# Attention units taken in pairs, with the rope products of both between their latent products

## The diff under test

The scores of units U and U+1 are issued together in the order latent(U), rope(U), rope(U+1), latent(U+1); the side work of both units follows, and then the two value products. In the second unit of a pair the rope products come first and open the accumulation. The waits are the same as before, each ahead of the first product of its unit, and ScalarE and VectorE keep their order but for the copy of `psO` (`oca`), which stands behind two exponentials of the next group rather than one.

```diff
--- before.py
+++ after.py
@@ -99,12 +99,14 @@
 def make_plan_b():
     plan = []
     side = side_plan()
-    for U in range(160):
-        plan.append(("S", U + 1))
-        plan += side.get(U, [])
-        plan.append(("unit", U))
+    for U in range(0, 160, 2):
+        plan.append(("S", U + 2))
+        for V in (U, U + 1):
+            plan += side.get(V, [])
+            plan.append(("unit", V))
         if U % 20 == 0 and U > 0:
             plan.append(("oca", U // 20 - 1))
+        plan.append(("PV", U))
     plan += [("oca", 7)]
     for U in range(160, 180):
         plan += side.get(U, [])
@@ -563,8 +565,8 @@
                               stop=True).then_inc(F_full, 1)
 
 
-            def scores(U):
-                b, pair, c = U // 40, (U // 20) % 2, U % 20
+            def scores_begin(U):
+                b = U // 40
                 if U == 0:
                     for h in range(4):
                         pe.wait_ge(*tdone(("ctk", h + 1)))
@@ -577,22 +579,37 @@
                         pe.wait_ge(F_done[i], max(v // 6 + 1 for v in TB.F.values() if v % 6 == i))
                 else:
                     pe.wait_ge(a_exp, U - 1)
-                if c == 0 and pair == 0 and b > 0:
+                if U % 40 == 0 and b > 0:
                     for h in range(4):
                         pe.wait_ge(*fdone(("q", b + 1, h)))
                     pe.wait_ge(p_qr, 2 * b + 2)
-                k0 = c * 128
+
+            def latent(U, first):
+                b, pair, k0 = U // 40, (U // 20) % 2, (U % 20) * 128
                 ps = psA[U % 2]
+                for hh in range(2):
+                    q0 = b * 2048 + (2 * pair + hh) * 512
+                    ins = pe.matmul(ps[:, hh * 512:(hh + 1) * 512], lhsT=ckvT[:, k0:k0 + 128],
+                                    rhs=QpT[:, q0:q0 + 512], start=first, stop=not first)
+                return ins
+
+            def rotary(U, first):
+                b, pair, c = U // 40, (U // 20) % 2, U % 20
+                ps, k0, r0 = psA[U % 2], c * 128, b * 1024 + pair * 512
                 Qr = QrR if c < 16 else QrU
                 for hh in range(2):
-                    q0 = b * 2048 + (2 * pair + hh) * 512
-                    pe.matmul(ps[:, hh * 512:(hh + 1) * 512], lhsT=ckvT[:, k0:k0 + 128], rhs=QpT[:, q0:q0 + 512],
-                              start=True, stop=False)
-                r0 = b * 1024 + pair * 512
-                for hh in range(2):
                     ins = pe.matmul(ps[:, hh * 512:(hh + 1) * 512], lhsT=KrT[hh * 64:hh * 64 + 64, k0:k0 + 128],
-                                    rhs=Qr[hh * 64:hh * 64 + 64, r0:r0 + 512], start=False, stop=True)
-                ins.then_inc(S_full, 1)
+                                    rhs=Qr[hh * 64:hh * 64 + 64, r0:r0 + 512], start=first, stop=not first)
+                return ins
+
+            def scores(U):
+
+                scores_begin(U)
+                latent(U, True)
+                rotary(U, False).then_inc(S_full, 1)
+                scores_begin(U + 1)
+                rotary(U + 1, True)
+                latent(U + 1, False).then_inc(S_full, 1)
 
             scores(0)
             for step in PLAN_B:
@@ -600,19 +617,20 @@
                 if kind == "S":
                     if step[1] < 160:
                         scores(step[1])
-                elif kind == "unit":
-                    U = step[1]
-                    c = U % 20
-                    pe.wait_ge(a_exp, U + 1)
-                    if U == 0:
-                        for i in (4, 5):
-                            pe.wait_ge(F_done[i], max(v // 6 + 1 for v in TB.F.values() if v % 6 == i))
-                    elif c == 0:
-                        pe.wait_ge(a_oc, U // 20)
-                    for hh in range(2):
-                        ins = pe.matmul(psO[:, hh * 512:(hh + 1) * 512], lhsT=ckv_tok[:, c * 128:(c + 1) * 128],
-                                        rhs=PT[U % 4][:, hh * 512:(hh + 1) * 512], start=(c == 0), stop=(c == 19))
-                    ins.then_inc(e_pv, 1)
+                elif kind == "PV":
+                    for U in (step[1], step[1] + 1):
+                        c = U % 20
+                        pe.wait_ge(a_exp, U + 1)
+                        if U == 0:
+                            for i in (4, 5):
+                                pe.wait_ge(F_done[i], max(v // 6 + 1 for v in TB.F.values() if v % 6 == i))
+                        elif c == 0:
+                            pe.wait_ge(a_oc, U // 20)
+                        for hh in range(2):
+                            ins = pe.matmul(psO[:, hh * 512:(hh + 1) * 512], lhsT=ckv_tok[:, c * 128:(c + 1) * 128],
+                                            rhs=PT[U % 4][:, hh * 512:(hh + 1) * 512], start=(c == 0),
+                                            stop=(c == 19))
+                        ins.then_inc(e_pv, 1)
                 elif kind == "gate":
                     i = step[1]
                     j, n, k = i // 4, (i // 2) % 2, i % 2
```

## What the kernel has to compute

```python
ckv = _rmsnorm(c_kv, kv_norm_g)
q_ropes = (_rope(q_rope), q_rope)               # rotated for new keys, plain for cached ones
logits = einsum('bqhn,bkhn->bhqk', qn, kn) + einsum('bqhr,bkr->bhqk', qr, kr)
p = softmax(logits * ATTN_SCALE)                # over all 2560 keys
attn = einsum('bhqk,bkhv->bqhv', p, v_all)
y = x + gate * (concat([a_out, attn * silu(g_b)]) @ w_o)
y = _rmsnorm(y, final_g)
```

## The kernel as it stood

| what | value |
|---|---|
| median of 3 runs | 673.24 us (671.21 to 675.63) |
| profiled execution, its own time | 674.21 us |
| its span, slowest core (2) | 672.2 us |
| spans of all cores | 665.2 to 672.2 us |
| TensorE matmul busy | 586.8 us (87%) |
| VectorE busy | 402.6 us (60%) |
| ScalarE busy | 369.5 us (55%) |
| mean granted TensorE clock, core 2 | 0.946 |
| VectorE busy from 400 to 440 us | 38.48 us |
| TensorE busy from 400 to 440 us | 36.12 us |
| waits of the exponential on scores, 290 to 620 us | 61.9 us, 99 times |
| waits of the exponential on `accD`, 290 to 620 us | 18.9 us, 26 times |

### One profiled run, no edit

The page is one execution under the profiler, slowest core; times in us unless marked ns, Lnnn a source line. Parts: engine busy times, 40 slices in busy tenths (PEclk is TensorE's granted clock), DMA queues, the critical chain, the costliest instruction groups (busy, mean ns, idle before and its releaser), DMA issues.

```text
span 672.2 us, 9626 instructions; the slowest of 8 cores (665.2 to 672.2 us)
## 1 busy us (share of the span) xinstructions
PE 586.8 (87%) x2697; PEld 236.1 (35%) x2748; DVE 402.6 (60%) x513; ACT 369.5 (55%) x585; POOL 119.2 (18%) x171
## 2 busy tenths in 40 slices
PE   1897857999997997997899998899999999999774
PEld 0135323435443543443333333333333333333221
DVE  1004246353436516514586899998979797988644
ACT  3103655475456456444465666667767677676422
POOL 4000063423347255156300000000000000000000
PEclk9998968988997999998899999999999999999867
DMA  8999931021112101000796134030202121211313
GB/s 211 323 286 293 300 107 65 1 69 57 17 42 84 18 1 63 1 1 1 108 213 149 51 114 161 38 109 0 99 28 95 32 77 50 83 44 63 126 62 126
DMA packets 19906, 63.36 MB, mean 94 GB/s; under 512 B 4496, under 2 KB 5520, under 8 KB 17808
## 3 DMA queue, kind: packets, MB, share of 16 engines
q1 hardware_dynamic: 14832, 56.32, 24.5%
q0 software_dynamic: 5024, 6.42, 6.7%
HBM read 58.29 MB, written 10.88 MB: 103 GB/s over the span
## 4 chain that ended last, share of the span: by engine, by line
PE 68%; DMA 9%; ACT 7%; DVE 7%; issue 6%; POOL 2%; SPq 0%; ACTq 0%; DVEq 0%; POOLq 0%
PE p_M L664 11%; PE p_O L613 10%; PE p_A L392 9%; PE p_A L589 9%; PE p_A L593 6%; DMA s_g_v_bc<-g_v 3%; PE p_O L392 3%; PE p_A L401 3%; DMA s_aout<-w_ada 3%; DVE s_accD L1109 3%; PE p_M L637 2%; PE p_A L412 2%; ACT s_xn L704 2%; PE p_O L401 2%; PE p_M L437 2%
## 5 line engine op out<-in xcount | busy, mean ns | idle before, releaser
L832 ACT ACTIVATE s_PT<-p_A 128x1024 bf16<-128x1024 f32 x160 | 163.5, 1023 | 88.9 <-PE p_A L593 64.1
L1109 DVE TENSOR_TENSOR s_accD<-s_accD,s_PT 128x1024 f32<-128x1024 f32 x152 | 185.8, 1222 | 20.1 <-ACT s_PT L832 10.2
L613 PE MATMUL p_O<-s_PT,s_ckv_tok 128*128 128x512 bf16 x310 | 93.8, 381 | 8.8 <-ACT s_PT L832 5.5
L589 PE MATMUL p_A<-s_QpT,s_ckvT 128*128 128x512 bf16 x313 | 94.5, 382 | 0.6
L593 PE MATMUL p_A<-s_QrR,s_KrT 64*128 64x512 bf16 x256 | 50.2, 388 | 0.0
L890 DVE TENSOR_SCALAR s_xn<-s_xin,s_rst 128x1024 bf16<-128x1024 f32 x20 | 14.7, 774 | 53.7 <-ACT s_rst L683 53.7
L589 PEld LDWEIGHTS p_A<-s_QpT,s_ckvT 128*128 128x128 bf16 x320 | 30.9, 98 | 39.0 <-issue 2.9
L664 PE MATMUL p_M<-s_w_gate,s_aout 128*128 128x512 bf16 x125 | 35.3, 403 | 8.1 <-DVE s_sgb L1122 4.1
L613 PEld LDWEIGHTS p_O<-s_PT,s_ckv_tok 128*128 128x128 bf16 x320 | 24.9, 97 | 49.1 <-issue 33.0
L960 DVE TENSOR_REDUCE s_ss<-s_sga 128x4 f32<-128x512 f32 x20 | 13.7, 685 | 45.6 <-POOL s_sga L1194 45.6
L704 ACT ACTIVATE s_xn<-s_xin 128x1024 bf16<-128x1024 f32 x20 | 21.0, 1054 | 33.6 <-DMA s_xin<-xp 19.6
(11 more groups left out here) (231 smaller groups left out, 856.7 us busy)
## 6 DMA issues: line engine op xcount, KB each, us to landing
s_xin<-xs SPq DMA_DIRECT2D x16, 512.0 KB, 4.5
s_xres<-xs SPq DMA_DIRECT2D x16, 512.0 KB, 3.8
ys<-s_yres SPq DMA_DIRECT2D x16, 512.0 KB, 2.8
s_wo_st<-w_o SPq DMA_DIRECT2D x8, 512.0 KB, 3.5
s_xin<-xp SPq DMA_DIRECT2D x4, 512.0 KB, 9.0
s_QpT<-w_ada SPq DMA_DIRECT2D x2, 1024.0 KB, 13.3
s_aout<-w_ada SPq DMA_DIRECT2D x2, 1024.0 KB, 19.7
s_sgb<-w_ada SPq DMA_DIRECT2D x2, 1024.0 KB, 25.0
```

Source lines behind the costliest of these rows:

```text
L589: pe.matmul(ps[:, hh * 512:(hh + 1) * 512], lhsT=ckvT[:, k0:k0 + 128], rhs=QpT[:, q0:q0 + 512], start=True, stop=False)
L613: ins = pe.matmul(psO[:, hh * 512:(hh + 1) * 512], lhsT=ckv_tok[:, c * 128:(c + 1) * 128], rhs=PT[U % 4][:, hh * 512:(hh + 1) * 512], star ...
L832: act.activation(out=PT[U % 4][:, :], in_=psA[U % 2][:, :], func=AF.Exp).then_inc(a_exp, 1)
L1109: dve.tensor_tensor(out=ad[:, :], in0=ad[:, :], in1=PT[U % 4][:, :], op=ALU.add).then_inc(v_acc, 1)
```

## Measured

New time over old: 1.0167, so slower.

| what | before | after |
|---|---|---|
| median | 674.31 us (671.21 to 675.63) | 684.91 us |
| ratio, 95% interval | | 1.0167 (1.014 to 1.0195) |
| profiled execution, its own time | 674.21 us | 682.67 us |
| its span, slowest core | 672.2 us | 680.7 us |
| first to last start of the attention exponentials, mean of 8 cores | 297.4 us | 305.9 us |

The kernel became slower by 10.6 us in the medians, 1.7% by the ratio. The median of before is now that of four runs. Medians, here and in the experiments, count the runs in which cores of one die had a lower clock (one of the four of after, 742.18 us; the median of the other three is 683.98), and the ratios leave such runs out.

A forecast was written before the change was run, and what follows sets the result against it. The prediction took TensorE as nearly full in the attention loop, VectorE close behind. Of 16 us saved, VectorE's limit left 9; row-sum stalls added 7, for a net gain of 2: 671 us, 8 in 10 between 658 and 684.

The forecast's parts named there:

- The prediction's own slower case: Attention loop: eight row-sum stalls in full (10 us), VectorE not catching up, each side-work lump adding its wait: 684 us.
- The saving, 16 us: TensorE in the attention loop: two of four height switches per pair go, 0.10 us each, over 80 pairs: 16 us.
- The cap by VectorE: Attention blocks: VectorE limits the saving; the first block gains nothing, the others perhaps 3 us each: 9 us remain.
- The price of a sum, 1.22 us: VectorE in the attention loop: a pair's two sums need 2.44 us, against about 2.4 us on TensorE.
- The row sums, 7 us: Eight row sums: late logarithm stalls TensorE up to 1.3 us each, taken as 0.9: 7 us added.
- The waits of the scores outside the row sums: Attention loop: VectorE evictions wait longer in the same way as the row sums; no size given.

## Afterwards

### Why the prediction was wrong

The main cause: the change puts the side work of TensorE (row sums, value up-projection, output projection) behind the scores of two units instead of one. ScalarE and VectorE meet its results in their own order and stand still, and TensorE's waits on exponentials rise from 5.5 to 30.9 us. Over the whole attention TensorE's idle time rises by 20.5 us in the mean of the cores, more than the 11.9 us by which fewer switches shorten its busy time. With TensorE's side work put ahead of the paired scores and nothing else changed, the kernel took 659.05 us (ratio to before 0.9741) instead of 684.91 (1.0167); the same edit in the old, unpaired kernel brought nothing (1.004).

- **The forecast** was 671 us, a gain of 2, with 658 to 684 as the range: 16 us saved by fewer switches, 7 of them lost to VectorE's limit, 7 us added by stalls at the row sums, and nothing for the later evictions. Measured were 684.91. The prediction's own slower case, row-sum stalls in full and waits at each lump of side work, 684 us, is what came.
- **The saving, 16 us: right in mechanism.** It was read as 0.10 us per switch between products of 128 and of 64 rows. A pair without waits took 2.37 us where two units had taken 2.58, and with the ropes put apart again it took 1.71 us instead of 1.50 up to the next work. TensorE's busy time in the attention fell by 11.9 us. The Trainium skill, TensorEngine Tiling (Array Packing), section Key Properties, says that a change of tiling mode, not of tile, drains the TensorE; the trace agrees in where the time goes: the step between the two rope pairs costs nothing beyond their slots, and the steps into and out of them about 0.10 us each.
- **The cap by VectorE, 9 of 16 us kept: wrong as it was worked out.** I let the first query block gain nothing, since VectorE was busy for 38.48 of 40 us from 400 to 440 us, and the others 3 us each. But that window lies almost wholly in the second block. In the kernel before (core 2) VectorE was busy for 61.76 of 75.57 us in the first block and for 69.65 of 75.59 in the second. In the kernel with the side work first, the attention took 17 us less than before: 3.6 in the first block, 2.7 in the second, the one in which VectorE is fullest, 5.3 and 5.4 in the others, with VectorE busy for 36.62 of 40 us in one stretch. A share of 87% before (34.76 of 40) was no ceiling: part of VectorE's idle time was waiting that a TensorE in time takes away. The price of a sum, 1.22 us, was low for a run of them: three took 3.88 us, so that the next starts 1.33 us after the last. In the changed kernel itself the joined ropes are worth 6.2 us, and not because of the cap: most of the rest of the saving only shortened TensorE's waits.
- **The row sums, 7 us: mechanism right, size too small.** Up to 1.3 us of stall at each was worked out and then cut to 0.9 without a row for it. The trace shows 1.37 us at seven of the eight, 9.6 us (the eighth stands behind the attention); ScalarE was idle for 4.10 us there where 2.9 had been reckoned. With the logarithm moved two units later these waits were gone and 8.5 us came back. With the row sum alone placed one unit later in the old kernel, the same kind of stall appeared, 1.05 us, and the kernel took 682.13 us instead of 673.51.
- **The waits of the scores outside the row sums: no number in the sum.** This is the step that failed. The prediction said that VectorE's evictions (its reads of finished products out of PSUM) wait longer in the same way, and put no time on it. VectorE waits 14.1 us for the projection from 440 to 600 us where it waited 6.4, its sums then come in bunches, and TensorE waits 15.7 us at the second unit's rope products; 3 us more are lost behind the last exponential. Without the 9.6 us of the row sums TensorE's idle time in the attention still rose by 10.9 us, against 11.9 saved: 1 us of the saving is left, where the forecast kept 9. With the row-sum waits taken away by the moved logarithm the attention took 297.1 us, as before the change (297.4), though part of that can be what this edit itself costs (in the old kernel it cost 4.5 us). The waits at the rope products stay in that kernel (19.0 us), and the side work put first brings them down to 4.0.
- **What stays open** is how the 15.7 us divide. Followed back in the trace, 9.8 begin with an exponential held up by VectorE's sums, behind evictions of the projection or of the value up-projection, and 5.1 with late scores and, nearly always, ScalarE's own side work between the exponentials. No run moved one kind of side work by itself, and none separates products that come too late from side work that no longer fills the wait ahead of the scores.

### What to carry to other kernels

When independent work of one engine is regrouped, look at what then stands behind the bigger group: every other engine that waits in order for that later work also holds back what it could have done meanwhile. Give each such wait a number in the sum; here the row-sum stall that was sized came out at 9.6 us for 7, and the waits left unsized used up nearly the whole saving. A regrouping can be right and its neighbour's place wrong: the same pairs gave 684.9 us with the side work behind the scores and 659.1 with it ahead. And check in which stage a window lies before a limit is read from it.

### What the runs showed of the hardware

The switch between products of 64 and of 128 rows costs about 0.10 us in either direction at a granted clock of 1.00 (0.53 us from latent to rope products and 0.33 from rope products to the next, where slots of 0.22 us would make 0.44 and 0.22), and two successive pairs of half-height products follow each other without it (0.54 us for four products and one switch). Sums of 128x1024 elements that each add to the result of the one before take 1.22 us alone and follow each other at 1.33 us (3.88 us for three). Of the idle time of an engine that was busy for 34.76 of 40 us, nearly 2 us per 40 could still be filled (36.62), so that busy share alone gave no ceiling.
